# A hybrid streaming block on eight cores: another order of loads and projections, seven ring buffers, and exps, logs and choices regrouped

## The edit

The ring has seven buffers: the two new ones lie over `wq_a` and are the first two. The query weights of units 1 to 4 and 7 share the buffer of `w_gate`, units 5 and 6 use `wzi`. The own tokens' rows are no longer loaded a second time to have their norms in both halves; the inverse norms are copied by a small DMA (`own_root`). The norms come in batches of one, one, two and four blocks; four small tables come in one load, two others in another. On PE, `values(0)` and half of `values(1)` come ahead of `keys_turned(0)`, and `queries_and_gate(1)` is cut into pieces that stand inside the end of group 0. `peer_queries(1)` precedes slot 0. On ScalarE the exp and log work of neighbouring blocks stands together behind one call that selects the table set holding both functions. The choices' steps stand one to four behind a slot.

```diff
-RING = 5
+RING = 7
-NATURAL = [("x", 3), ("x_dup", 0), ("x", 2), ("x", 1), ("x", 0), ("x_dup", 1), ("x", 7), ("x", 6), ("x", 5), ("x", 4)]
-BATCHES = [slice(0, 2), slice(2, 5), slice(5, 10)]
+BATCHES = [slice(0, 1), slice(1, 2), slice(2, 4), slice(4, 8)]
+QUARTER = [0, 1, 2, 3, 3, 0, 1, 2]
+KEYS = [0, 1, 0, 1, 1, 0, 1, 0]
...
-        rings = [pool_mem[:, n * 2 * D:(n + 1) * 2 * D] for n in range(4)] + [pool_mem[:, 3 * chunk:3 * chunk + 2 * D]]
+        rings = [m[:, n * 2 * D:(n + 1) * 2 * D] for m, n in ((wq_a_mem, 0), (wq_a_mem, 1), (pool_mem, 0), (pool_mem, 1), (pool_mem, 2), (pool_mem, 3))]
+        rings.append(pool_mem[:, 3 * chunk:3 * chunk + 2 * D])
-        wq_of = [wq_a, wq_b, wq_a, wq_b, wq_a, wq_b, wzi[:, 0], wzi[:, 1]]
-        QUARTER = [0, 1, 2, 3, 2, 3, 0, 1]
+        wq_of = [wq_a, w_gate, w_gate, w_gate, w_gate, wzi[:, 0], wzi[:, 1], w_gate]
+        def kk_of(n):
+            return st_flat if n in (5, 7) else kk[:]
...
+            def own_roots(g):
+                sp.wait_ge(S["ready"], len(BATCHES) if g > 0 else 1)
+                for half in range(2):
+                    load(own_root[half * T:(half + 1) * T, g:g + 1], stat[T:, 2, 4 * g:4 * g + 1], L["dup_in"])
...
# gather(s), GpSimd
                 elif s == 0:
+                    pool.wait_ge(S["q_ps"], 1)
+                elif s == 2:
                     pool.wait_ge(S["part"], 2)
-                elif s == 2:
+                elif s == 4:
                     pool.wait_ge(S["swkv"], 2)
...
# slot(n), VectorE
-                k = n // TOPK + 1
-                if k < PH and k != UNITS and 7 <= at < 11:
-                    for step in range(4 * (at - 7), 4 * (at - 7) + 4):
-                        choose(k, step)
+            def chosen(k, lo, hi):
+                for step in range(lo, hi):
+                    choose(k, step)
...
+            slots(0, 5)
+            cap(4)
+            chosen(1, 0, 2)
+            slot(5)
+            chosen(1, 2, 5)
+            slot(6)
+            chosen(1, 5, 8)
...
# ScalarE
+            def exps_and_logs():
+                nc.scalar.preload_act_table_set("natural_log_exp_and_others")
...
-            slots(13, 14)
+            slot(12)
+            exps_and_logs()
+            log_forget(4)
+            exps(5)
+            gate_exps(1)
+            slot(13)
+            values(4)
             probs_turned(1)
-            slots(14, 15)
+            slots(14, 16)
+            peer_queries(2)
+            slot(16)
+            exps_and_logs()
             decay_suffix(4)
             level_decays(1, 0)
+            log_forget(5)
...
# PE
             forgets(0)
+            values(0)
             forgets(1)
+            values(1, 0, HC)
             keys_turned(0)
             suffix(0)
             total_decays(0)
-            values(0)
+            values(1, HC, DC)
+            queries_and_gate(0)
+            state_step(0)
             suffix(1)
-            values(1)
-            state_step(0)
-            queries_and_gate(0)
...
             outputs_from_state(0)
-            mixed_out(0, 1, mix_sw)
+            own_state()
+            queries_and_gate(1, 0, 4)
             outputs_turned(0)
-            own_state()
+            queries_and_gate(1, 4, 5)
             mixed_out(0, 0, mix_hg)
+            queries_and_gate(1, 5, 7)
             turned_x(0)
             halves_summed(0, B_Y[0])
+            queries_and_gate(1, 7, DC)
             peer_queries(0)
             peer_turned(0)
             peer_scores(0)
-            queries_and_gate(1)
             normed_rows(0)
             window_projected(1)
+            peer_queries(1)
             slot(0)
```

More of the change, by code:

```diff
@@ L149, in build @@
         wout = sb("wout", [P, DC, D])
-        wq_a = sb("wq_a", [P, DC, HW])[:]
+        wq_a_mem = sb("wq_a", [P, DC * HW])
         x2 = sb("xblk", [P, 2, DC, P])
@@ L505, in inverse_norm, with grown_state @@
                 dve.sem_inc(S["xroot"], 1)
+            def grown_state(g):
+                if g == 0:
+                    dve.wait_ge(S["kdv"], 1)
+                dve.wait_ge(S["bt_sb"], g + 1)
+                for h in range(HG):
+                    done = v.scalar_tensor_tensor(state[:, h, :], state[:, h, :], btot[:, h:h + 1],
+                                                  bank(B_KDV, 1, HG)[:, h, :], ALU.mult, ALU.add)
+                done.then_inc(S["state"], 1)
             def last_x(g):
@@ L688, in _ @@
             inverse_norm(0, B_Y[0])
[L689 to L694, removed]
+            cap_silu(1)
+            silu(1)
             dve.wait_ge(L["iota_in"], 16)
             choose_first()
-            cap_silu(1)
@@ L705, in _ @@
             window_probs(1)
-            slots(12, 14)
+            slot(12)
+            cap(5)
+            slot(13)
+            choose(1, 15)
+            slot(14)
+            keys_and_forget(5)
+            slots(15, 17)
             scale_x(6)
-            slots(14, 16)
+            slot(17)
             decayed_keys(4)
             decayed(1, 0)
-            cap(5)
-            slots(16, 18)
+            slot(18)
+            add_to_later(5)
+            slot(19)
             weights(1, 0)
-            keys_and_forget(5)
@@ L715, in _ @@
-            slots(18, 21)
-            decayed(1, 1)
[L717 to L720, removed]
+            slot(20)
+            chosen(2, 0, 3)
+            slot(21)
+            chosen(2, 3, 6)
+            slot(22)
+            chosen(2, 6, 9)
+            slot(23)
+            decayed_keys(5)
+            decayed(1, 1)
+            slot(24)
+            chosen(2, 9, 12)
+            slot(25)
+            chosen(2, 12, 15)
+            cap(6)
@@ L721, in _ @@
+            slot(26)
             weights(1, 1)
-            slot(23)
-            cap(6)
-            slot(24)
+            slot(27)
+            choose(2, 15)
             scale_x(7)
-            slots(25, 28)
+            slot(28)
+            keys_and_forget(6)
+            slots(29, 32)
+            cap(7)
+            slot(32)
+            chosen(3, 0, 3)
+            slot(33)
+            add_to_later(6)
+            chosen(3, 3, 4)
+            slot(34)
+            keys_and_forget(7)
+            slot(35)
@@ L727, in _ @@
+            chosen(3, 4, 7)
+            slot(36)
+            decayed_keys(6)
             decayed(1, 2)
-            keys_and_forget(6)
-            slots(28, 30)
+            slot(37)
+            add_to_later(7)
+            chosen(3, 7, 9)
+            slot(38)
             weights(1, 2)
-            slots(30, 32)
-            decayed_keys(6)
-            add_to_later(6)
+            chosen(3, 9, 10)
+            slot(39)
+            chosen(3, 10, 13)
+            slot(40)
+            chosen(3, 13, 15)
@@ L734, in _ @@
+            slot(41)
+            decayed_keys(7)
             decayed(1, 3)
-            slot(32)
+            slot(42)
+            choose(3, 15)
             weights(1, 3)
[L737 to L744, removed]
-            dve.wait_ge(S["stp"], BLOCKS)
-            dve.wait_ge(S["bt_sb"], 2)
-            for h in range(HG):
-                done = v.scalar_tensor_tensor(state[:, h, :], state[:, h, :], btot[:, h:h + 1],
-                                              bank(B_KDV, 1, HG)[:, h, :], ALU.mult, ALU.add)
@@ L760, in _ @@
             slots(52, 56)
-            for at in range(4):
-                for step in range(4 * at, 4 * at + 4):
-                    choose(UNITS, step)
-                slot(56 + at)
-            slots(60, 67)
+            chosen(4, 0, 4)
+            slot(56)
+            chosen(4, 4, 8)
+            slot(57)
+            chosen(4, 8, 12)
+            slot(58)
+            chosen(4, 12, 15)
+            slots(59, 62)
+            choose(4, 15)
+            slots(62, 66)
+            chosen(5, 0, 2)
+            slot(66)
+            chosen(5, 2, 4)
             last_x(0)
-            slots(67, 69)
+            slot(67)
+            chosen(5, 4, 6)
+            slot(68)
+            chosen(5, 6, 8)
             finish(0)
-            slots(69, NHK)
+            for m in range(4):
+                slot(69 + m)
+                chosen(5, 8 + 2 * m, min(10 + 2 * m, 15))
+            slots(73, 75)
+            choose(5, 15)
+            for k in (6, 7):
+                first = TOPK * (k - 1)
+                slots(first - 5, first + 1)
+                for m in range(8):
+                    slot(first + 1 + m)
+                    chosen(k, 2 * m, min(2 * m + 2, 15))
+                slots(first + 9, first + 11)
+                choose(k, 15)
+            slots(107, NHK)
             last_x(1)
@@ L969, in _ @@
             exps(1)
+            keys_turned(0)
             decay_suffix(0)
-            keys_turned(0)
             total_decays(0)
-            values(0)
+            values(1)
+            squares(2)
+            squares(3)
             log_forget(1)
-            decay_suffix(1)
-            values(1)
+            root(2)
             part_scaled(0)
             exps_silu(0)
```

(233 more changed lines are left out.)

310 lines of the change are left out of this document (142 added, 168 removed).

## The computation

```python
def reference(x, ...):
    h = _rmsnorm(x, norm1_g)                 # 1024 tokens, 1024 wide
    proj = h @ w_in                          # q, z (forget), i (values), gate, swq, swkv
    hg_out = _hgrn2_group(...)               # gated recurrence: log_f, k = (1-lb)*sigmoid(-z)
    sw_out = _swa_group(...)                 # sliding window of 128, ALiBi, sinks
    x = x + concatenate([hg_out, sw_out]) @ w_out
    x = x + _peer(_rmsnorm(x, norm2_g), ...) # below
    return _rmsnorm(x, final_norm_g)

def _peer(h, wq, subkeys, u, v):
    q = (h @ wq).reshape(T, 8, 256)
    s1, s2 = the two halves of q against 128 subkeys each
    v1, i1 = top_k(s1, 16); v2, i2 = top_k(s2, 16)
    sc, ci = top_k(v1[..., :, None] + v2[..., None, :], 16)
    idx = e1 * 128 + e2                      # 8 heads x 16 experts of 16384 for each token
    gates = softmax(sc)
    a = gelu(einsum('td,thkd->thk', h, u[idx])) * gates
    return einsum('thk,thkd->td', a, v[idx])
```

## The kernel as it stood

| | before |
|---|---|
| time, median of 3 | 683.74 us |
| the profiled execution's own time | 682.0 us |
| its span (slowest core, core 4) | 680.2 us |
| spans of the eight cores | 657.7 to 680.2 us |
| PE busy | 489.6 us (72%) |
| VectorE busy | 334.3 us (49%) |
| ScalarE busy | 265.7 us (39%) |
| GpSimd busy | 153.1 us (23%) |
| moved by the 16 DMA engines | 176.77 MB, 260 GB/s on average |
| of it by the gathers' queue | 134.23 MB |

### Profiler output for the unedited kernel

One profiled execution on the slowest core, in us unless ns is written; L12 is line 12 of the kernel. 1 busy time (PEld: TensorE's weight loads), 2 busy tenths in 40 slices (PEclk: granted clock), 3 DMA queues, 4 the chain that ended last, 5 costly groups with the idle time before them and its releaser, 6 DMA issues.

```text
span 680.2 us, 5625 instructions; the slowest of 8 cores (657.7 to 680.2 us)
## 1 busy us (share of the span) xinstructions
PE 489.6 (72%) x1822; PEld 190.1 (28%) x1822; DVE 334.3 (49%) x782; ACT 265.7 (39%) x627; POOL 153.1 (23%) x137
## 2 busy tenths in 40 slices
PE   3269999999969599897968367664556755746664
PEld 1023463455434133342333132230211201300100
DVE  0522115543632875488547543483483484384333
ACT  0322043211043567637657443451542242342222
POOL 0000100011023123222322212224233334434220
PEclk9776887888878989997998677866865857856556
DMA  7991326700499979776876998799999999999993
GB/s 222 326 329 77 124 57 223 259 26 25 145 313 345 342 255 309 248 254 190 298 254 217 317 308 308 253 312 288 344 302 303 338 330 339 343 332 335 336 336 133
DMA packets 26860, 176.77 MB, mean 260 GB/s; under 512 B 3664, under 2 KB 4304, under 8 KB 8528
## 3 DMA queue, kind: packets, MB, share of 16 engines
q0 software_dynamic: 18432, 134.23, 59.2%
q1 hardware_dynamic: 8400, 42.20, 18.7%
HBM read 175.89 MB, written 0.52 MB: 259 GB/s over the span
## 4 chain that ended last, share of the span: by engine, by line
PE 45%; DMA 25%; ACT 12%; DVE 11%; SPq 3%; issue 3%; POOL 1%; POOLq 0%; DVEq 0%
DMA pool<-peer_uv,rows 19%; PE ps L1392 11%; PE ps L1119 8%; PE ps L1106 6%; DVE pool L624 5%; PE ps L1355 5%; DMA wout<-x 3%; SPq L230 3%; PE ps L1202 2%; DMA pool<-peer_uv,lead_row 2%; PE ps L1327 2%; ACT L929 2%; ACT diag L935 2%; ACT wts L932 1%; PE ps L1134 1%
## 5 line engine op out<-in xcount | busy, mean ns | idle before, releaser
L1392 PE MATMUL ps<-pool,diag 128*64 128x512 f32 x512 | 190.4, 836 | 147.3 <-ACT diag L935 144.7
L344 POOL DMA_INDIRECT pool<-peer_uv,rows x127 | 142.3, 1120 | 331.1 <-PE ps L1392 319.2
L624 DVE SCALAR_TENSOR_TENSOR pool<-pool,xblk 128x1024 f32<-128x1024 f32 x64 | 78.1, 1225 | 89.9 <-DMA pool<-peer_uv,rows 89.6
L1392 PEld LDWEIGHTS ps<-pool,diag 128*64 128x64 f32 x512 | 33.4, 169 | 274.3 <-ACT diag L935 252.1
L929 ACT ACTIVATE dots<-dots 128x1 f32<-128x1 f32 x128 | 25.8, 202 | 191.4 <-DVE pool L624 190.8
L624 DVE SCALAR_TENSOR_TENSOR pool<-pool,h 128x1024 f32<-128x1024 f32 x64 | 77.0, 1222 | 42.7 <-DMA pool<-peer_uv,rows 37.2
L1106 PE MATMUL ps<-wzi,xblk 128*128 128x512 f32 x128 | 68.4, 678 | 23.0 <-DVE ez L386 12.6
L1119 PE MATMUL ps<-wzi,xblk 128*128 128x512 f32 x128 | 72.3, 710 | 0.0
L935 ACT ACTIVATE diag<-pair,wts 128x64 f32<-128x64 f32 x128 | 44.5, 348 | 4.2
L333 POOL TENSOR_TENSOR xblk<-xblk,g1c 128x1024 f32<-128x1024 f32 x5 | 9.5, 1895 | 146.8 <-DMA xblk<-xT 146.8
L1106 PEld LDWEIGHTS ps<-wzi,xblk 128*128 128x128 f32 x128 | 25.8, 214 | 55.8 <-issue 55.4
(11 more groups left out here) (244 smaller groups left out, 571.8 us busy)
## 6 DMA issues: line engine op xcount, KB each, us to landing
xblk<-xT SPq DMA_DIRECT2D x8, 512.0 KB, 4.7
wout<-x SPq DMA_DIRECT2D x8, 512.0 KB, 11.6
wq_a<-w_query SPq DMA_DIRECT2D x2, 2048.0 KB, 11.8
wout<-w_out SPq DMA_DIRECT2D x1, 4096.0 KB, 15.3
pool<-w_query SPq DMA_DIRECT2D x2, 2048.0 KB, 13.4
wzi<-w_query SPq DMA_DIRECT2D x2, 2048.0 KB, 24.7
wzi<-w_z SPq DMA_DIRECT2D x2, 1024.0 KB, 10.2
wzi<-w_i SPq DMA_DIRECT2D x2, 1024.0 KB, 20.0
```

The source lines that it names most:

```text
L344: pool.indirect_dma_start(rings[s % RING], None, a["peer_uv"], bass.IndirectOffsetOnAxis(ap=at, axis=0)).then_inc(uv_in[s % RING], 16)
L624: v.scalar_tensor_tensor(u[n % RING], u[n % RING], 1.0, h2[g], ALU.mult, ALU.mult, accum_out=dots[:, n:n + 1]).then_inc(S["dot"], 1)
L1392: done = mm(bank(B_ACC[g])[half * T:(half + 1) * T], diag[:, n % DIAGS], vr[n % RING][:, half * HW:(half + 1) * HW], start=(m == 0), stop= ...
```

## Timing with the edit

Change in run time: -9.4%.

The changed kernel takes 620.5 to 620.8 us where its cores run undisturbed, against 684.34 us before; the ratio is 0.906, 95% interval 0.903 to 0.909. (Its median over ten runs is 633.28 us, because in most of them two or more of its cores were held at a lower clock.) The kernel before took 682.4 to 696.6 us in all ten of its runs beside it, and in its profiled execution four cores were held lower from 60 us on. In later runs on two chips it took 669.4 to 671.1 us where no core was held, and on one of these the changed kernel took 621.0 us. So about 50 of the 64 us are the change's, and about 14 go with the cores held lower.

The account below looks back on a forecast made before the run. Loads, then PE, were taken to bound the kernel up to the first gather; behind it, expert gathers and the slots freeing their buffers. 167 (first gather) + 454 (transfers) + 10 (stalls) + 12 (tail) = 643 us, 624 to 660 in 8 of 10 cases.

Parts of the forecast that it names:

- the stretch behind the first gather: From the first gather to the end: 454 us of transfers, 10 us of stalls and 12 us after the last landing.
- first gather near 167: Start of the gathers: first gather issued near 167 us instead of 185.75, through its new buffer and the new order.
- The first term: Ahead of the gathers: one-block second norm batch, no duplicated inputs, and values(0) and half of values(1) earlier; 10 to 12 us.
- The second term: At the first gather: its buffer moves from w_q, still read by queries_and_gate(1), to wq_a; about 7 us.
- 454 us for 150 MB at 330 GB/s: Behind the first gather: about 150 MB, 134.2 of them gathers, come at an average 330 GB/s in 454 us.
- 10 us of stalls: Behind the first gather: 10 us added for what still stalls.
- 12 us from the last landing to the end: Tail of the kernel: 12 us between the last landing and the end.
- common visits of exps and logs: ACT's table loads behind the first gather: common visits remove about half of them.
- two more buffers: Behind the first gather: two added buffers carry the gathers over the stalls that remain; no separate size given.
- The strongest other way: Behind the first gather: four engines' fixed orders clash, gathers drain at 270 GB/s between 200 and 500 us; about 690 us.

## Afterwards

### Why the time fell by more than predicted

The prediction was 643 us, range 624 to 660; the kernel took 620.5. The direction was right, and so was the stretch behind the first gather. The step that failed is the start of that stretch, "first gather near 167".

**The main cause of the measured outcome** has two parts, each shown by undoing it: the work ahead of the gathers is ordered so that they start earlier (with the old order put back alone the kernel took 653.5 us, so 33 us are lost), and the DMA engines are kept busy behind the start (44 us, with the three parts undone together). Undone one at a time, those three are the calls for a common table set (25 us), two more ring buffers (16 us) and the spread of the top-k steps (3 to 7 us). Of these gains the change pays back about 22 us: with all four undone its remaining order is that much slower than the kernel before (678.8 and 657.7 us at the end of two cores of nearly the same mean clock, and 517 against 494 us from the first gather to the end). 33 + 44 - 22 = 55, against 50 measured where no core was held. The other 14 of the 64 us are no part of the change. The 684 us of the kernel before go with four cores held at 0.78 to 0.80 of full clock between 60 and 130 us in its profile, the 620.5 us of the changed kernel with none; between the medians over ten runs each, 684.3 and 633.3 us, lie 51 us.

**The first gather: the step that failed.** The forecast took 185.75 us from the slowest core and subtracted 19 us for the change. Two things were wrong with it. First the starting point: that core was held at 0.80 to 0.81 of full clock from 60 us up to there. Core 7 of the same execution, at full clock, issued its first gather at 164.3 us; these 21.5 us are no property of the kernel and could be read from the profile before. Then the size: between cores at full clock the first gather came 27.0 us earlier (164.3 and 137.3), between cores held lower 31.7 us (185.75 and 154.1), and not 19. In the changed kernel it was at 137 to 142 us at full clock and at 152 to 154 us on the two cores held lower.
**The size of the reorder, term by term.** The forecast gave 10 to 12 us to the order of the projections and the smaller norm batches, and 7 us to the new buffer of the first gather. The first term was too small: by the end of the window projections of the first block 25.6 us were won on core 7 (87.4 us before, 61.8 after). 18 of them are PE's idle time (29.0 us before, 11.0 after). About 6 are clock: before, PE idled from 20 to 30 and again from 40 to 50 us, its granted clock averaged 0.59 to 0.75 between 20 and 60 us, and the same matmuls took longer (the forget and value projections 35.1 us, against 30.7 with the clock at 2.4 GHz throughout, and two small groups 3.9 against 2.1). The rest is a step of the state that now stands behind that point. The loads and norm batches that the forecast named first brought 1.5 us when the order was put back: other waits stood right behind theirs. The second term worked as described and was paid back: from the end of the retrieval's first queries to the first gather it took 9.8 us before and 4.7 after, since the gather no longer waits for its buffer, but from the window projections to those queries it took 67.1 and 70.8 us, with pieces of the second projection of queries and gate now in between. Net it brought about 1 us instead of 7.

**Behind the first gather: right in each term, in part by luck.** The forecast was 454 us for 150 MB at 330 GB/s and 10 us of stalls, then 12 us from the last landing to the end, 476 us in all. On core 4 149 MB came; the slot of the last gather began, after waiting for it, 464.9 us after the first was issued, and the end came 11.9 us behind that:

```profile
605.22 1.22 DVE L648 SCALAR_TENSOR_TENSOR wq_a<-wq_a,xblk 128x1024 f32<-128x1024 f32 x1 [1.21 <-DMA wq_a<-peer_uv,rows]
```

Together it is 476.8 us, on core 7 469.5. In the first 200 us from the first gather on the rate rose from 276 to 301 GB/s; from 350 us on it was 337 GB/s with the DMA engines at 0.99. But the 330 GB/s were chosen between the rates of two stretches and not built from gains and costs. That gains of 44 us and a cost of about 22 us would leave just this rate was not forecast, so the hit does not bear out each mechanism.

**Table loads.** The forecast let common visits of exps and logs remove half of them (it was 25 of 60, 9 by the regrouping and 16 by the calls) and two more buffers carry the gathers over what still stalls. The buffers do not carry them over a load: with seven buffers and no calls for the common set, 16 more loads of 1.283 us cost 24.9 us. ScalarE makes the diagonal that PE's matmuls need before they free a buffer, so a load in its queue delays every slot behind it. The same holds in the kernel before, with five buffers: seven such calls and nothing else took 11 loads away and 15.6 us.

**The strongest other way** (fixed orders that no longer fit each other, 690 us) exists but is smaller: it is the 22 us that the remaining order costs when nothing pays for it. Most of it is lost between the 9th and the 65th gather, 261 to 267 us over the eight cores against 240 to 247 in the kernel before. Whether the larger visits, the query weights that follow each other in one buffer, the places of the top-k steps or the extra 2 MB do it was not tried.

### What to carry to other kernels

Before taking a start time from the slowest core, look at every core's granted clock: a core held lower shows a start that belongs to its clock and not to the kernel. Look at early PE idle time first, since here it cost twice, 18 us as waiting and about 6 us as clock in the matmuls around it. Where one engine switches between exp and log between the steps of a pipeline, a call for the set that holds both was the cheapest gain here (seven calls, 15.6 us), and deeper buffers did not replace it.

### What the runs showed of the hardware

- Under the load of these kernels two to four cores of the eight were granted 0.77 to 0.81 between 60 and 130 us in some executions, in neighbouring pairs (0 and 1; 6 and 7; 2 to 5; 4 to 7), while the others mostly had 0.93 to 1.00; in other executions none were. In the kernel before it was worth 21.5 us on the start of the gathers.
- A load of ScalarE's table on the path of a slot cost the end 1.4 to 1.55 us (15.6 us for 11, 24.9 us for 16), a little more than its own 1.283 us.
- With eight cores gathering rows of 8 KB, core 4 moved 327 GB/s over the last 63 gathers with five buffers (the kernel before) and 338 GB/s with seven, both at a DMA busy share of 0.99; in the first 200 us from the first gather on the share went from 0.83 to 0.90. So most of the gain lies in how much of the time the engines are busy, and little in the rate.
